# Attention and output projection of a streaming encoder layer run step by step in one stage

## The chip, the core and the metric

The program runs on one core of one Trainium2 chip. The metric is the device time of one execution in microseconds (us). The engines have their own instruction streams and meet through semaphores: TensorE (PE; PEld is its weight load), VectorE (DVE), ScalarE (ACT), GpSimd (POOL) and SyncE (SP), which issues nearly all DMAs.

## The reference

```python
u_a, v_a, z_a, q, k, v_b, z_b = _project(xp, w_in[l], ln_v_g[l], ln_v_b[l])   # 2048 frames, 1024 wide
a_out = _sgu_prompt(u_a, v_a, w_s, b_s)                # gated mixing in chunks of 128 frames
scores = einsum('bnqhd,bnkhd->bnhqk', qc, kb) * (HEAD_DIM_B ** -0.5) + bias     # 8 heads of 64
p = jax.nn.softmax(scores, axis=-1)                    # own chunk of 64 and the 8 before it
b_out = einsum('bnhqk,bnkhd->bnqhd', p, vb)
y = jnp.concatenate([a_out * jax.nn.silu(z_a), b_out * jax.nn.silu(z_b)], axis=-1)
out = jnp.einsum('bse,ed->bsd', y, w_out)
x = _layernorm(ALPHA * x + out, g, bb)
```

The same is done for 8 running streams of 16 new frames, whose keys and values begin with 128 cached rows.

## The kernel before

There are 2176 rows (16 tiles of 128 prompt rows, and one tile that holds the 16 rows of each of the 8 streams) and three stages, each with its own block of instructions, so that no engine begins a stage before all have ended the one before.

**Input projection** (`input_projection`). It makes all of q, k, v and the gates and stores them in HBM. Products in fp32 are made of parts: an operand is split in a high and a low part (fp32r), and high x high, high x low and low x high are added.

**Attention** (`attention`). The loop is over four pairs of heads, and inside it over the 16 query tiles t, so there are 64 steps. A tile sees `key_tiles(t)` = min(t, 4) + 1 key tiles. In a step `scores` (L996) multiplies q, whose high part lies in both halves of the partitions, by a k whose high part lies in partitions 0 to 63 and whose low part in 64 to 127, so that a matmul of 128 rows makes two of the products: for t of 4 and more, 2 heads x 2 halves of 320 keys x 2 parts = 8 matmuls. VectorE adds the bias and takes the minimum (`add_bias`, L921), ScalarE takes the exponential, VectorE divides by the sum (`normalise`, L928, L930); TensorE transposes the result (`turn`, L1006), ScalarE copies it out of PSUM (L872), TensorE multiplies by v two steps later (`weigh`, L1019), two heads in the two column halves of the array, and VectorE gates it (L940). An fp32 matmul that is no transpose shows as two. One pair's results go back to HBM in chunks of four tiles. Meanwhile GpSimd splits W_out, two of its eight column blocks for each pair (L854, L856).

**Output projection** (`output_projection`). For each tile y comes back from HBM, is split by ScalarE and VectorE (`low`, L1255), and TensorE makes two halves of 512 columns, 24 matmuls each (`project`, L1356). VectorE adds the residual of a half and takes its statistics (`residual`, L1264, L1267), then finishes the layer norm of the tile (`finish`: L1273, L1276, L1282), and SP stores it. The attention of one stream lies between the halves of two tiles (`stream`).

Each engine's order is as written; nothing reorders it. Four PSUM banks hold output halves, three the transposes.

Of the kernel before, what the change touches and what calls it, by code (L numbers as in the profile page):

```python
# [57 lines left out]
def hybrid_stream_step(nc, x, x_t, w_all, w_sgu, b_sgu, ln_v_g, ln_v_b, rel_rev, ln_g, ln_b,  # L58
                       cache_k, cache_v, y_out, v_all, k_tail, gv_out):
    f32, f32r = mybir.dt.float32, mybir.dt.float32r  # L60

    ctx = ExitStack()
    with ctx:
# [9 lines left out]
        s_y = dram("s_y", [2 * GRP, P, T])  # L73
# [3 lines left out]
        outer = ctx.enter_context(ExitStack())  # L77

        def sb(stack, name, shape, dt=f32):
            return stack.enter_context(nc.sbuf_tensor(name, shape, dt))  # L80


        ident = sb(outer, "ident", [P, P])
        big = sb(outer, "big", [P, T])
        par = sb(outer, "par", [P, 4 * 512])
        st_b = [sb(outer, f"st_b{s}", [P, 512]) for s in range(2)]
        bias_next = sb(outer, "bias_next", [P, 2 * WIN])
        wts = sb(outer, "wts", [P, GRP, P])
        minus_half = sb(outer, "minus_half", [P, 1])
        eps = sb(outer, "eps", [P, 1])  # L90
        qs = sb(outer, "qs", [P, GRP, P])
        ks = sb(outer, "ks", [P, GRP, P])

        bias_loaded = ctx.enter_context(nc.semaphore("bias_loaded"))
        st_b_stored = [ctx.enter_context(nc.semaphore(f"st_b_stored{s}")) for s in range(2)]
        input_projection(nc, x_t, w_all, w_sgu, b_sgu, ln_v_g, ln_v_b, rel_rev, s_gate, s_va, s_q, s_k, s_z, s_y,
                         s_rel, s_skew, v_all, k_tail, ident, big, par, bias_next, wts, minus_half, eps, qs, ks, st_b,
                         bias_loaded, st_b_stored)
        wo_h = sb(outer, "wo_h", [P, KC, D], f32r)
        wo_l = sb(outer, "wo_l", [P, KC, D], f32r)  # L100

        yh = [sb(outer, "yh0", [P, KC, P], f32r)]
        yl = [sb(outer, "yl0", [P, KC, P], f32r)]
        kt = sb(outer, "kt", [P, GRP, SKEYS])
        k_loaded = ctx.enter_context(nc.semaphore("k_loaded"))
        y_loaded = [ctx.enter_context(nc.semaphore(f"y_loaded{s}")) for s in range(2)]
        xt_loaded = [ctx.enter_context(nc.semaphore(f"xt_loaded{s}")) for s in range(2)]
        y_high = ctx.enter_context(nc.semaphore("y_high"))
        y_split = ctx.enter_context(nc.semaphore("y_split"))
        y_stored = [ctx.enter_context(nc.semaphore(f"y_stored{s}")) for s in range(2)]  # L110
        attention(nc, x, cache_k, w_all, s_q, s_k, s_z, s_y, s_skew, v_all, gv_out, ident, big, par, bias_next, wts,
                  minus_half, eps, bias_loaded, st_b, st_b_stored, wo_h, wo_l, yh, yl, y_loaded, xt_loaded,
                  y_high, y_split, y_stored, kt, k_loaded)
        output_projection(nc, x, ln_g, ln_b, cache_k, cache_v, s_z, s_y, s_skew, v_all, y_out, ident, big, par,
                          minus_half, eps, qs, ks, wo_h, wo_l, yh, yl, y_loaded, xt_loaded, y_high, y_split, y_stored, kt, k_loaded)


def input_projection(nc, x_t, w_all, w_sgu, b_sgu, ln_v_g, ln_v_b, rel_rev, s_gate, s_va, s_q, s_k, s_z, s_y,
                     s_rel, s_skew, v_all, k_tail, ident, big, par, bias_next, wts, minus_half, eps, qs, ks, st_b,
                     bias_loaded, st_b_stored):  # L120
# [8 lines left out]
    with ctx:  # L129
# [19 lines left out]
        kf = bias_next[:, 0:640]  # L149
# [64 lines left out]
        def _(sp):  # L214
# [69 lines left out]
            def store_k(p):  # L284
                sp.wait_ge(kf_full, p * 2 + 2)
                sp.dma_start(k_tail[p, :, :], kf).then_inc(kf_stored, 16)
# [37 lines left out]

# [348 lines left out]
def turned_banks(t):  # L673

    return -(-2 * key_tiles(t) // 4)


def attention(nc, x, cache_k, w_all, s_q, s_k, s_z, s_y, s_skew, v_all, gv_out, ident, big, par, bias_next, wts,
# [11 lines left out]
    with ctx:  # L690
# [37 lines left out]
        pv_done = sem("pv_done")  # L728
        y_ready = sem("y_ready")
        raw_o_loaded = [sem(f"raw_o_loaded{s}") for s in range(2)]  # L730
        wo_high = sem("wo_high")
        wo_done = sem("wo_done")


# [715 lines left out]
```

## Time and profile before

| what | us |
|---|---|
| runs shown: median (lowest to highest of 3) | 1170.11 (1166.11 to 1170.15) |
| the profiled execution, its own time | 1168.34 |
| its span, first to last instruction | 1166.3 |
| TensorE busy in the span | 1112.8 (95%) |
| VectorE / ScalarE / GpSimd busy | 508.5 / 331.5 / 93.4 |
| input projection, 0 to 704 | 704 |
| attention, 704 to 955.4 | 251.4 |
| output projection, 955.4 to the end | 210.9 |

The span is what the trace covers; about 2 us of the execution's time lie around it. A busy TensorE is not TensorE at its peak, because the ends of its matmuls are modelled: the start of one to the start of the next tells what one costs.

### The profile page before, as it was taken

Reading aid. Unit: us, or ns where it says so; the run is one execution under the profiler, and the core shown is the slowest. Engines: PE = TensorE matmul, PEld = TensorE weight load, DVE = VectorE, ACT = ScalarE, POOL = GpSimd, SP = SyncE. Lnnn points to the kernel's source line nnn. Section 1 sums busy time; section 2 is a strip of 40 time slices with the busy share of each in tenths; the row PEclk is TensorE's granted clock in tenths of the full one; section 3 lists DMA queues with packets and bytes.
Section 4 is the critical chain, followed back from the end, with each engine's and each line's share of the span. In section 5 each row is a group of like instructions: output and inputs, shape, how many; then the busy total and the mean of one; then the engine's idle time right before and its main releaser. Section 6 shows DMA issues by size and latency. Waiting matters only on the chain. (4 is left out here: it accounts for less than half of the span.)

```text
span 1166.3 us, 19127 instructions
## 1 busy us (share of the span) xinstructions
PE 1112.8 (95%) x6792; PEld 982.2 (84%) x6792; DVE 508.5 (44%) x1060; ACT 331.5 (28%) x690; POOL 93.4 (8%) x114
## 2 busy tenths in 40 slices
PE   6999999999999999999999995989898989999997
PEld 5999999999899999999999994878787877777775
DVE  4400112022222232222223225888888865665655
ACT  4411111111111111111111113768686761111110
POOL 0000000000000000000000010220202001111111
PEclk9999999999999999999999996999999999999999
DMA  8561111011342343244234339978787806545541
GB/s 275 184 193 64 55 38 56 26 66 43 120 155 81 109 148 115 93 139 144 76 109 152 110 97 226 272 193 197 188 197 179 198 29 201 164 127 158 161 135 72
DMA packets 127939, 155.81 MB, mean 134 GB/s; under 512 B 9097, under 2 KB 89121, under 8 KB 127905
## 3 DMA queue, kind: packets, MB, share of 16 engines
q1 hardware_dynamic: 123584, 139.63, 41.0%
q10 hardware_dynamic: 4320, 15.73, 4.2%
q8 instruction: 20, 0.33, 0.1%
q14 instruction: 15, 0.11, 0.0%
HBM read 101.56 MB, written 56.91 MB: 136 GB/s over the span
## 5 line engine op out<-in xcount | busy, mean ns | idle before, releaser
L601 PE MATMUL bank<-xh,wh 128*128 128x384 f32 (+1 forms) x1120 | 404.9, 362 | 9.4 <-DVE xl L487 7.9
L601 PE MATMUL bank<-xh,wl 128*128 128x384 f32 (+1 forms) x1120 | 401.1, 358 | 0.0
L601 PE MATMUL bank<-xl,wh 128*128 128x384 f32 (+1 forms) x1120 | 400.5, 358 | 0.0
L601 PEld LDWEIGHTS bank<-xh,wh 128*128 128x128 f32 x1120 | 211.0, 188 | 28.4 <-issue 9.1
L601 PEld LDWEIGHTS bank<-xh,wl 128*128 128x128 f32 x1120 | 210.8, 188 | 18.3
L601 PEld LDWEIGHTS bank<-xl,wh 128*128 128x128 f32 x1120 | 211.0, 188 | 17.5
L864 ACT ACTIVATE prob<-prob,low 128x640 f32<-128x640 f32 (+4 forms) x128 | 96.7, 756 | 66.2 <-DVE low L921 65.8
L1356 PE MATMUL out_ps<-wo_h,yh 128*128 128x512 f32 x272 | 109.5, 403 | 1.6 <-DVEq L1251 1.6
L1356 PE MATMUL out_ps<-wo_h,yl 128*128 128x512 f32 x272 | 106.3, 391 | 0.0
L1356 PE MATMUL out_ps<-wo_l,yh 128*128 128x512 f32 x272 | 106.1, 390 | 0.0
L514 DVE SCALAR_TENSOR_TENSOR st_b<-st_b,bank 128x384 f32<-128x384 f32 (+1 forms) x40 | 24.3, 607 | 181.0 <-ACT st_b L432 108.7
L1019 PE MATMUL o_ps<-pt,v 128*64 128x128 f32 x1120 | 77.5, 283 | 21.5 <-DVE st_b L940 14.4
L921 DVE CUSTOM_DVE_ANT_0 prob<-s_ps,bias 128x640 f32<-128x640 f32 (+4 forms) x128 | 90.0, 736 | 13.7 <-PE s_ps L996 10.6
L996 PE MATMUL s_ps<-k,q 128*128 128x320 f32 (+2 forms) x448 | 85.7, 331 | 8.3 <-DMA k<-s_k 8.2
L1019 PEld LDWEIGHTS o_ps<-pt,v 128*64 128x64 f32 x1120 | 61.7, 139 | 36.3 <-DVE st_b L940 16.8
L482 DVE TENSOR_TENSOR wl<-raw,wh 128x1024 fp32r<-128x1024 f32 x29 | 35.4, 1221 | 125.5 <-ACT wh L371 125.5
L567 DVE SCALAR_TENSOR_TENSOR st_b<-bank,st_a 128x384 fp32r<-128x384 f32 (+1 forms) x40 | 24.4, 611 | 144.2 <-ACT st_a L454 144.2
L930 DVE TENSOR_SCALAR prob<-prob,rden 128x640 f32<-128x640 f32 (+4 forms) x128 | 77.2, 603 | 4.5
L872 ACT ACTIVATE pt<-pt_ps 128x512 f32<-128x512 f32 (+1 forms) x168 | 75.8, 512 | 7.9 <-PE pt_ps L1006 7.8
L1006 PE MATMUL pt_ps<-ident,prob 128*128 128x128 f32 x560 | 77.6, 285 | 0.0
L996 PEld LDWEIGHTS s_ps<-k,q 128*128 128x128 f32 x448 | 68.8, 195 | 10.0 <-DMA k<-s_k 8.9
L1006 PEld LDWEIGHTS pt_ps<-ident,prob 128*128 128x128 f32 x560 | 62.4, 145 | 11.3 <-issue 11.3
(115 smaller groups left out, 818.0 us busy)
## 6 DMA issues: line engine op xcount, KB each, us to landing
raw<-w_all ACTq DMA_DIRECT2D x30, 512.0 KB, 3.3
q<-s_q SPq DMA_DIRECT2D x60, 256.0 KB, 6.0
par<-x SPq DMA_DIRECT2D x17, 512.0 KB, 3.3
big<-s_y SPq DMA_DIRECT2D x16, 512.0 KB, 5.3
y_out<-r SPq DMA_DIRECT2D x16, 512.0 KB, 3.1
k<-s_k SPq DMA_DIRECT2D x30, 256.0 KB, 7.2
big<-s_va SPq DMA_DIRECT2D x17, 256.0 KB, 3.3
big<-s_gate SPq DMA_DIRECT2D x17, 256.0 KB, 3.5
```

Source lines behind the costliest of these rows:

```text
L482: nc.vector.tensor_tensor(wl[s][:], raw[s][:], wh[s][:].bitcast(f32), ALU.subtract).then_inc(w_ready, 1)
L514: nc.vector.scalar_tensor_tensor(out=st, in0=st, scalar=1.0, in1=bank[c][:, 0:n], op0=ALU.add, op1=ALU.mult).then_inc(evac[c], 1)
L567: nc.vector.scalar_tensor_tensor(out=st_b[e % 2][:, 0:n].bitcast(f32r), in0=bank[c][:, 0:n], scalar=QSCALE if kind == "q" else 1.0, in1=st ...
L601: last = nc.tensor.matmul(bank[c][:, 0:width], w[s][:, kc, :], xx[:, kc, t0:t0 + width], start=kc == 0 and a == 0, stop=kc == KC - 1 and a ...
L864: nc.scalar.activation(prob[s][:, 0:n], prob[s][:, 0:n], ACT.Exp, bias=low[:, s:s + 1], scale=-1.0, accum_out=den[:, s:s + 1]).then_inc(ex ...
L872: nc.scalar.activation(pt[t % 2][:, 4 * e:4 * e + m, :], pt_ps[(BANKS[t] + e) % 3][:, 0:m, :], ACT.Copy).then_inc(pt_copied, 1)
L921: nc.vector.tensor_tensor_reduce(out=out, in0=src, in1=b, scale=1.0, scalar=MASKED, op0=ALU.add, op1=ALU.min, accum_out=low[:, s:s + 1]).t ...
L930: nc.vector.tensor_scalar(prob[s][:, 0:n], prob[s][:, 0:n], rden[:, s:s + 1], None, ALU.mult).then_inc(normed, 1)
L996: last = nc.tensor.matmul(s_ps[h][:, b, 0:m], q[:, h, part, t * P:(t + 1) * P], k[:, h, k0 + at:k0 + at + m], start=part == 0, stop=part == 1)
L1006: last = nc.tensor.transpose(pt_ps[(BANKS[t] + e) % 3][:, i - 4 * e, :], prob[(2 * t + h) % 4][:, b * P:(b + 1) * P], ident[:])
L1019: last = nc.tensor.matmul(o_ps[64 * h:64 * h + 64, 0:P], v[:, t + 1 - nk + b, 64 * h:64 * h + 64], pt[t % 2][:, 2 * b + h, :], start=b == ...
L1356: last = nc.tensor.matmul(out_ps[2 * s + h][:], y[s][:, c, :], w[:, c, 512 * h:512 * h + 512], start=c == 0 and a == 0, stop=c == KC - 1 a ...
```

## The change

Attention and output projection become one stage, `attention_and_output`. Its work is a list of 72 units: for each tile t the four pairs of heads, and after each of the first eight tiles one stream. Each engine goes through steps; in step s it does the first part of unit s and the last part of unit s - 1, and from step 6 on most steps also hold a quarter of an output tile: 12 matmuls of 512 columns into one PSUM bank.

```diff
+def unit_order():
+    units = []
+    for t in range(PTILES):
+        units += [("pair", t, p) for p in range(GRP)]
+        if t < SB:
+            units.append(("stream", t, None))
+    return units
...
+def gate_step(tile):
+
+    return PLACE["pair", tile, GRP - 1] + 2 if tile < PTILES else PLACE["stream", SB - 1, None] + 2
+
+
+def output_schedule(order):
+
+    split, quarters, ends = [], {}, []
+    for k, tile in enumerate(order):
+        at = max(gate_step(tile), split[-1] if split else 0, ends[k - 2] + 1 if k > 1 else 0)
+        start = max(at + 1, ends[-1] + 1 if ends else 0)
+        for j in range(4):
+            quarters[start + j] = (k, j // 2, j % 2)
+        split.append(at)
+        ends.append(start + 3)
+    return split, quarters, ends
...
+            load_wo(0)
+            load_wo(1)
...
+            for g in range(4, KC):
+                sp.wait_ge(wo_done, g - 1)
+                load_wo(g)
...
+            for step in range(STEPS):
+                for t in range(PTILES):
+                    if gate_step(t) == step:
+                        gate(t)
...
+                if step < NU:
+                    for h in range(heads_of(step)):
+                        normalise(step, h)
...
+                if step - 1 in ENDS and ENDS.index(step - 1) < EARLY:
+                    finish(ENDS.index(step - 1))
+                if step in QUARTERS and QUARTERS[step][2] == 1:
+                    n, h, _ = QUARTERS[step]
+                    residual(n, h)
...
+                for n in range(TILES):
+                    if SPLIT[n] == step:
...
+                        nc.vector.tensor_tensor(yl[n % 2][:], src, yh[n % 2][:].bitcast(f32),
+                                                ALU.subtract).then_inc(y_split, 1)
...
+                runs = key_runs(t)
+                for first, count, at in runs:
+                    for i, (a, c) in enumerate(((0, 0), (0, 1), (1, 0))):
+                        for h in range(2):
+                            rows = slice(HD * h, HD * h + HD)
+                            last = nc.tensor.matmul(s_ps[h][:, at:at + count * P], q[t % 2][rows, a * GRP + p, :],
+                                                    k[rows, c * GRP + p, first * P:(first + count) * P],
+                                                    start=i == 0, stop=i == 2)
...
+            def project(n, h, c0, c1):
+                if h == 0 and c0 == 0:
                     pe.wait_ge(y_split, n + 1)
...
+                if n == 0 and c0 == 0:
+                    pe.wait_ge(wo_done, KC // 2 * (h + 1))
...
+                groups = turned_groups(step - 1) if 1 <= step <= NU else 0
+                for e in range(min(2, groups)):
+                    turn(step - 1, e)
...
+                if step in QUARTERS:
+                    n, h, part = QUARTERS[step]
+                    project(n, h, 4 * part, 4 * part + 2)
+                if groups > 2:
+                    turn(step - 1, 2)
+                if step in QUARTERS:
+                    project(n, h, 4 * part + 2, 4 * part + 4)
+                if 1 <= step <= NU:
+                    weigh(step - 1)
```

The tables that this code makes: 81 steps. The first output tile is split in step 5 and projected in steps 6 to 9. For the tiles up to the eighth, the step with the first pair of the next tile (10, 15, ... 40) holds no quarter; in it VectorE gates one tile, finishes the one projected before and splits the next, whose first quarter is in the step that follows. From step 41 to 80 every step holds a quarter. The stream tile is the ninth.

`scores` now has a head's 64 rows of q and k in one half of the partitions: three products for each of two runs of keys, the two heads by turns, 12 matmuls for t of 4 and more (k is a ring of six tiles, so the runs are 384 and 256 columns, or 512 and 128 in four of twelve tiles). q, k, v and the gate come tile by tile for all heads (1 MB for q and k of one tile). The bias of all heads is loaded once. The eight blocks of W_out are loaded through the two buffers that later hold the layer norm's gain and offset.

The places of which the prediction speaks, first TensorE in a step of attention before (one pair of heads, t of 4 and more):

```order
L1019 MATMUL o_ps<-pt,v 64x128 x10
L1003 REGISTER_ALU
L1006 MATMUL pt_ps<-ident,prob 128x128 x4
L1003 REGISTER_ALU
L1006 MATMUL pt_ps<-ident,prob 128x128 x6
L993 REGISTER_ALU
L996 MATMUL s_ps<-k,q 128x320 x4
```

TensorE now, from the stream's products with its values in step 20 to the first matmuls of a quarter in the step after it (o_ps<-vc and vnew: the stream; L1320 turns the stream's result):

```order
L1302 MATMUL o_ps<-vc,pt 32x128 x4
L1302 MATMUL o_ps<-vnew,pt 32x128 x4
L1244 MATMUL s_ps<-k,q 128x384 x6
L1244 MATMUL s_ps<-k,q 128x256 x6
L1277 MATMUL pt_ps<-ident,prob 128x128 x8
L1320 MATMUL o_ps<-ident,so 128x128
L1334 MATMUL out_ps<-wo_h,yh 128x512
L1334 MATMUL out_ps<-wo_l,yh 128x512
L1334 MATMUL out_ps<-wo_h,yl 128x512
```

The output projection's matmuls moved from a stage of their own to behind the scores and transposes of each step.

VectorE before, in the output projection, for the second half of a tile:

```order
L1264 SCALAR_TENSOR_TENSOR r<-par,out_ps 128x512
L1267 BN_STATS stats_o<-r 128x6
L1271 REGISTER_ALU
L1273 BN_AGGR mv_o<-stats_o 128x2
L1275 REGISTER_ALU
L1276 SCALAR_TENSOR_TENSOR r<-r,mv_o,gain 128x1024
L1282 SCALAR_TENSOR_TENSOR r<-r,rstd_o,offset 128x1024
```

VectorE now, in such a step as 25 (first pair of a tile): the gate, bias and normalisation of two heads, the layer norm's two passes, and the split of the next output tile (yl).

```order
L1134 SCALAR_TENSOR_TENSOR big<-o_ps,z0 128x512
L1104 ISA prob1,low<-s_ps0,bias 128x640
L1104 ISA low 128x1
L1104 ISA prob2,low<-s_ps1,bias 128x640
L1104 ISA low 128x1
L1121 RECIPROCAL rden<-den 128x1
L1123 TENSOR_SCALAR prob1<-prob1,rden 128x640
L1121 RECIPROCAL rden<-den 128x1
L1123 TENSOR_SCALAR prob2<-prob2,rden 128x640
L1180 SCALAR_TENSOR_TENSOR par<-par,mv_o1,gain 128x1024
L1187 SCALAR_TENSOR_TENSOR par<-par,rstd_o1,offset 128x1024
L1226 TENSOR_TENSOR yl0<-big,yh0 128x1024
```

The two passes moved from behind the statistics of the same half into the next step, ahead of the split.

SP now, at the start of the stage (gain and offset are at first the two buffers of W_out's blocks):

```order
L868 DMA q0<-s_q 128x8x128
L869 DMA k<-s_k 128x8x128
L897 DMA bias<-s_skew 128x8x320
L868 DMA q1<-s_q 128x8x128
L869 DMA k<-s_k 128x8x128
L873 DMA v<-v_all 128x512
L876 DMA z0<-s_z 128x4x128
L886 DMA gain<-w_all 128x1024
L886 DMA offset<-w_all 128x1024
```

Before, SP loaded q, k, v and z of the first pair for all 16 tiles here, and then the first two blocks of W_out.

## Rows read from the trace of the kernel before

**Rows 1.** Windows: length, busy time of each engine (instructions), granted clock, DMA share, GB/s.
```profile
0.00:704.00 704.00, 689.77 (x3620) 631.48 (x3620) 174.66 (x259) 128.90 (x207) 35.40 (x60) 1.00 0.34 111
704.00:711.00 7.00, 1.09 (x4) 0.72 (x4) 4.22 (x8) 1.28 (x1) 0.74 (x2) 0.50 0.75 236
711.00:726.00 15.00, 10.76 (x48) 8.28 (x48) 9.05 (x35) 6.87 (x20) 1.27 (x1) 0.70 0.99 217
726.00:955.40 229.40, 209.48 (x2088) 184.34 (x2088) 195.34 (x548) 167.74 (x405) 28.16 (x16) 0.98 0.75 185
955.40:1158.70 203.30, 201.64 (x1032) 157.37 (x1032) 120.97 (x204) 26.69 (x57) 26.21 (x33) 1.00 0.46 146
1158.70:1166.30 7.60, 0.04 (x1) 0.00 (x0) 4.29 (x6) 0.00 (x0) 1.65 (x2) 0.83 0.19 70
```

**Rows 2.** Timeline of TensorE, a step of attention: start, length, what, count.
```profile
857.24 1.42 PE L996 MATMUL s_ps<-k,q 128*128 128x320 f32 x8
858.59 1.31 PE L1019 MATMUL o_ps<-pt,v 128*64 128x128 f32 x20
859.83 1.31 PE L1006 MATMUL pt_ps<-ident,prob 128*128 128x128 f32 x10
860.90 1.42 PE L996 MATMUL s_ps<-k,q 128*128 128x320 f32 x8
```

**Rows 3.** Chain that ended last, in the output projection: start, length, what, count.
```profile
1129.47 0.45 PE ss_ps L1365 x8
...
1138.60 0.71 PE so_ps L1378 x16
...
1142.39 16.36 PE out_ps L1356 x72
```

**Rows 4.** Timeline, matmuls of 384 columns, the first and the last of five.
```profile
699.72 0.33 PE L601 MATMUL bank<-xl,wh 128*128 128x384 f32 x1
...
700.41 0.34 PE L601 MATMUL bank<-xh,wl 128*128 128x384 f32 x1
```

**Rows 5.** Timeline, end of the wait for the first scores of attention.
```profile
711.07 2.82 PE L996 MATMUL s_ps<-k,q 128*128 128x128 f32 x8 [5.76 <-DMA k<-s_k]
```

**Rows 6.** Groups of GpSimd by form: count, busy, mean ns, idle before.
```profile
L856 POOL TENSOR_TENSOR wo_l<-raw_o,wo_h 128x1024 f32 x8 | 19.2, 2406 | 1.3 <-POOL wo_h L854 0.8 <-DMA raw_o<-w_all 0.5
L854 POOL CAST wo_h<-raw_o 128x1024 f32 x8 | 9.1, 1141 | 142.2 <-DMA raw_o<-w_all 142.2
```

**Rows 7.** DMA issues: count, size of one, median us from issue to landing.
```profile
raw<-w_all ACTq DMA_DIRECT2D x30, 512.0 KB, 3.3
raw_o<-w_all SPq DMA_DIRECT2D x8, 512.0 KB, 9.3
```

**Rows 8.** Timeline of VectorE in a step of attention.
```profile
865.54 0.82 DVE L921 CUSTOM_DVE_ANT_0 prob<-s_ps,bias 128x640 f32<-128x640 f32 x1
...
866.29 0.82 DVE L921 CUSTOM_DVE_ANT_0 prob<-s_ps,bias 128x640 f32<-128x640 f32 x1
...
868.37 0.55 DVE L930 TENSOR_SCALAR prob<-prob,rden 128x640 f32<-128x640 f32 x1
```

**Rows 9.** Groups of VectorE by form, output projection.
```profile
L1267 DVE BATCH_NORM_STATS2 stats_o<-r 128x6 f32<-128x512 f32 x34 | 23.6, 694 | 1.2
L1264 DVE SCALAR_TENSOR_TENSOR r<-par,out_ps 128x512 f32<-128x512 f32 x34 | 23.3, 685 | 62.5 <-PE out_ps L1356 62.5
L1276 DVE SCALAR_TENSOR_TENSOR r<-r,mv_o,gain 128x1024 f32<-128x1024 f32 x17 | 22.0, 1294 | 1.4
L1282 DVE SCALAR_TENSOR_TENSOR r<-r,rstd_o,offset 128x1024 f32<-128x1024 f32 x16 | 20.6, 1285 | 8.3 <-POOL rstd_o L1205 8.3
L1255 DVE TENSOR_TENSOR yl<-big,yh 128x1024 fp32r<-128x1024 f32 x15 | 18.4, 1225 | 0.8 <-ACT yh L1216 0.4
```

**Rows 10.** Groups of ScalarE by form: the exponential of one head, the copy of four transposes.
```profile
L864 ACT ACTIVATE prob<-prob,low 128x640 f32<-128x640 f32 x96 | 78.9, 823 | 46.1 <-DVE low L921 46.0
L872 ACT ACTIVATE pt<-pt_ps 128x512 f32<-128x512 f32 x112 | 60.0, 580 | 5.1 <-PE pt_ps L1006 5.1
```

More of the change, by code:

```diff
@@ L108, in hybrid_stream_step @@
[L108 to L115, printed above, removed]
+                         s_rel, s_skew, v_all, k_tail, ident, big, par, wts, minus_half, eps, qs, ks, st_b_stored)
@@ L148, in input_projection @@
         st_a = [sb(f"st_a{s}", [P, 512]) for s in range(2)]
-        kf = bias_next[:, 0:640]
+        st_b = [sb(f"st_b{s}", [P, 512]) for s in range(2)]
+        kf = sb("kf", [P, T - SEQ + KEEP])
+        far = sb("far", [P, 1])
         vt = sb("vt", [P, 512])
@@ new lines, with heads_of, turned_groups, before @@
+UNITS = unit_order()
+NU = len(UNITS)
+PLACE = {(kind, a, b): u for u, (kind, a, b) in enumerate(UNITS)}
+def heads_of(u):
+    return 2 if UNITS[u][0] == "pair" else 1
+def turned_groups(u):
+    kind, t, _ = UNITS[u]
+    return -(-2 * key_tiles(t) // 4) if kind == "pair" else 2
+def before(count):
+    out = [0]
+    for u in range(NU):
+        out.append(out[-1] + count(u))
+    return out
+HEADS_BEFORE = before(heads_of)
+GROUPS_BEFORE = before(turned_groups)
+STREAMS_BEFORE = before(lambda u: UNITS[u][0] == "stream")
@@ new lines, in output_order, with key_runs @@
+def output_order():
+    orders = [[*range(i), PTILES, *range(i, PTILES)] for i in range(TILES)]
+    return min(orders, key=lambda o: output_schedule(o)[2][-1])
+ORDER = output_order()
+SPLIT, QUARTERS, ENDS = output_schedule(ORDER)
+STEPS = max(ENDS[-1], NU + 1) + 1
+TAIL = 2
+KR = 6
+def key_runs(t):
+    if t == 2:
+        return [(0, 1, 0), (0, 3, P)]
+    if t < 4:
+        return [(0, t + 1, 0)]
+    first = (t - 4) % KR
+    n = min(5, KR - first)
+    n = 3 if n == 5 else n
+    return [(first, n, 512 - n * P), ((first + n) % KR, 5 - n, 512)]
@@ L1207, in _ @@
-            with pool.Fori(0, TILES) as n:
+                nc.gpsimd.tensor_tensor(rstd[n % 2][:], rstd[n % 2][:], minus_half[:], ALU.pow).then_inc(rstd_ready, 1)
+            for n in range(TILES):
                 root(n)
@@ L1336, in _ @@
-            with dve.Fori(0, SB - 1) as i:
-                step(i, False)
-            step(SB - 1, True)
-            for h in range(2):
-                residual(PTILES, 0, h, 16 * (SB + 1), 16 * (SB + 1))
-            finish(PTILES, 0, parts=2)
+                    ready = r_ready if n < EARLY else last_ready
+                    nc.vector.scalar_tensor_tensor(out=r[n % 2][:, at], in0=r[n % 2][:, at], scalar=rstd[n % 2][:],
+                                                   in1=offset[:, at], op0=ALU.mult, op1=ALU.add).then_inc(ready, 1)
```

1028 lines of the change are left out of this document (465 added, 563 removed).

## Prediction

> **What bounds the kernel now.** I read the windows first: the reader is to see three stages, and in the last two, 704 to 1158.7, that TensorE is the engine with hardly a gap, but that attention begins badly (1.1 us of matmuls in 7 us, a granted clock of 0.50, then 0.70) [rows 1]. The input projection is not touched, so all of the forecast is in the 454.7 us from 704 to the last matmul and the 7.6 us behind it.
>
> Then the timeline of one step of attention, for what a matmul costs from start to start [rows 2]. Ten transposes take 860.90 - 859.83 = 1.07 us, 0.107 each. The step takes 860.90 - 857.24 = 3.66, TensorE's own work. Output matmuls of 512 columns take 16.36 / 72 = 0.227 [rows 3], those of 384 (700.41 - 699.72) / 4 = 0.173 [rows 4]. On the line through these two, 320 columns cost 0.146, eight of them 1.17. `weigh`, 20 matmuls of 64 columns in pairs, takes 1.24 up to the next transpose; if a pair costs what a transpose does it is 1.07 to 1.09 of matmuls and 0.15 for the change between whole and divided array. 1.17 + 1.07 + 1.09 and two such changes are 3.63, the step that is seen. So I trust these prices.
>
> **The change: TensorE's own work.** The 816 output matmuls stay: 816 x 0.227 = 185.4. Transposes and `weigh` stay. `scores` is new: 12 matmuls of 64 rows, the two heads in the two halves of the array. No row shows this form, so I bound it. Below: both heads run at once, and a pair costs one matmul of its width, 3 x (0.173 + 0.119) = 0.88, or 3 x (0.227 + 0.107) = 1.00 where the runs are 512 and 128; on average 0.92. Above: nothing overlaps, twice that, 1.84. A transpose is only 128 columns wide, which by the slope of the 384 and 512 prices is 0.054 of streaming, yet it costs 0.107: I take that for the time to load 128 columns of weights. `weigh` loads only 64 for each half and gets two for 0.109. A pair of the new scores loads 128 for each head, so I take 2 x 0.107 = 0.214 for a pair, or its width if that is more: 1.30 a unit, against 1.17 before.
>
> The Trainium skill speaks for the lower end: TensorEngine Tiling (Array Packing), Key Properties, says that tiles of the array are independent and can load weights and multiply in parallel. No row here has two tiles that each load 128 columns, so it is the first rival below; by it a unit's scores would be 0.92 and not 1.30.
>
> A unit then costs 1.30 + 1.09 + 1.09 and three changes of the array (0.45) = 3.93, and with a quarter of an output tile (12 x 0.227 = 2.72) a step is **6.65**. Sum of TensorE's work: 48 units of this size 188.6; 16 of tiles 0 to 3, by the same prices 1.5, 2.0, 3.0 and 2.9, 37.6; output 185.4; eight streams at some 1.8 (0.45 + 0.71 [rows 3], transposes, changes) 14.5. Together 426, against the 454.7 in which it was done before: the weaving can win 28 at most, if it waits for less than that.
>
> **The start.** Step 8 waits for all eight blocks of W_out, and in front of it lie only seven small units, a stream and two quarters, 18.5 us of work. Before, W_out had the whole of attention. SP now issues q and k of two tiles (2.1 MB), the bias (1.31), v and z (0.52), and then the first block (0.52): 4.45 MB at the 217 to 236 GB/s of this stretch [rows 1] is 20 us, so it lands at 724. GpSimd takes 1.14 + 2.41 = 3.55 a block [rows 6], 28.4 for eight, and one product of 1.3 between. With two buffers each next load must take under 3.6: it takes 3.3 in a quiet queue, 9.3 in a busy one [rows 7], and twice 1.3 MB of other loads stand ahead (y and x of the first tiles; q, k and v of tile 2), 5.7 each of which I count 2 as seen. 724 + 28.4 + 1.3 + 4 = **758**; 750 if the queue is quiet, 766 if all loads are late. By then 54 us have passed for 18.5 of work. Then 3 us for the keys of stream 1, which SP issues only behind that wait, and 1 to 2 for a slower clock after the idling, as in [rows 5], where eight small matmuls took 2.82: the scores of step 10 end at 771.
>
> **The steps without a quarter (10, 15, ... 40).** VectorE's string here, from the end of the scores: both heads normalised after 868.37 + 0.55 - 865.54 = 3.4 [rows 8], the layer norm 1.29 + 1.29, the split 1.23 [rows 9]: 7.3. The first quarter of the next tile waits for that split. TensorE meanwhile has the stream's rest, the next scores (from 1.6, when both biases are added: 866.29 + 0.82 - 865.54) and the transposes (from 3.4): it is through at 4.3 and waits 3. With the two small waits ahead some 4 a tile. From there to the scores after next: 7.3 + 2.72 + 0.22 + 0.15 + 1.09 + 0.15 + 1.28 + 0.33 of latency = 13.3. The block of five steps is 13.3 + 6.65 + 5.6 (the stream's scores are short) + 6.65 = 32.2. For tiles 2 and 3, with fewer keys, it is 28 each. So the scores of step 40 end at 771 + 56 + 4 x 32.2 = 956.
>
> **The rest.** Steps 40 and 41 once more 13.3, then 29 steps of 6.65: 1162; the remains of steps 71 and 72 are 5.0 + 5.2; eight quarters alone 21.8: 1194. The end from the last matmul on is the same string as before, 7.6: a span of **1202**, and with the 2.0 around it 1204, against 1168.3 of the execution shown, which stands 1.8 under the median.
>
> Where the cover holds: in a step with quarter VectorE has 3.4 and one half's 0.69 + 0.69 [rows 9], and ScalarE, which copies between the two exponentials [rows 10], puts off the second head to some 4.8 from the scores; 6.2 of 6.65, so it costs nothing. In the steps from 45 on, where layer norm and split come together (8.6), it is 2 late for the next bias; the transposes that need it come only at 13.3, it is ready by 12.2. If this cover were gone, each tile would cost up to 2, 16 in all. The bias's copies at a new pair, the trips of y through HBM and the waits for a new pair's k go; they were part of the 454.7.
>
> **The rivals.** (1) The heads overlap whole, weights too (0.92 a unit): 48 x 0.38 and 2 less for the small tiles, 1204 - 20 = **1184**. For it, that `weigh` overlaps two halves; against it, the 0.107 of a transpose. The skill's page named above is of this mind. (2) They don't overlap: 48 x 0.54 + 3 more, **1233**; against it again `weigh`. (3) The weaving does what it is for: something stands ready for every wait. Then only the 426 count: 704 + 7 for the first load + 426 + 7.6 + 2.0 = **1147**, faster by 1.8%. Place: step 8 and the seven blocks; it decides when of the 64 us of waits in my sum under 28 are left, that is, if W_out were ready by some 722, or by 747 with the blocks' 25 gone too. GpSimd's 28.4 behind a first block at 724 speak against both. (4) The waits are larger: VectorE's string runs into the next step in most steps, or code without loops has to be loaded while it runs; 1 us in each of 32 late steps would be **1236**.
>
> **How the numbers follow.** About 0.5% (6 us) is what a measurement of this kernel can tell from no change. Chances: the sum as it stands 0.48, within 1192 to 1216 by the start's 16 us and the blocks' 25; rival 1 0.20; rival 2 0.12; rival 3, whole or by more than half, 0.10; rival 4 0.10. Below 1164 and thus faster: 0.08, from rival 3. Between 1164 and 1176: 0.08, 0.02 from rival 3 in part and 0.06 from rival 1 with an early start (1184 - 8). Slower: 0.84. The range 1176 to 1236 leaves out rival 3 and the far ends of 2 and 4.
>
> **What the profile will show.** Step 8's first output matmul between 750 and 766, released by GpSimd's wo_l, and TensorE at a low clock shortly before. Pairs of score matmuls 0.21 apart (0.12 to 0.17: rival 1; 0.3: rival 2). Seven waits of about 3 us of output matmuls for VectorE's yl, and none from step 45 on, with a step of 6.65. I would be wrong if W_out is there before TensorE, or if steps from 45 on wait for VectorE.

## The result: 1202.2 us, forecast 1204

| | us |
|---|---|
| changed kernel, median of 4 (lowest to highest) | 1202.22 (1201.62 to 1204.38) |
| kernel before, beside it | 1170.11 (1166.11 to 1170.15) |
| ratio, 95% interval | 1.0286 (1.0261 to 1.0312) |
| profiled span, after and before | 1200.7 and 1166.3 |

The kernel is slower by 2.9%, within the likeliest case. The parts of the sum were off in both directions, by up to 7 us, and nearly cancelled.

The windows of the changed kernel answer to [rows 1] (length, busy time of each engine with its instructions, granted clock, DMA share, GB/s):

```profile
711.00:726.00 15.00, 6.69 (x36) 4.71 (x36) 7.42 (x25) 3.17 (x14) 6.82 (x7) 0.50 1.11 323
726.00:760.00 34.00, 22.67 (x145) 14.84 (x144) 25.67 (x59) 9.38 (x31) 22.65 (x13) 0.72 0.72 240
760.00:771.00 11.00, 9.44 (x81) 6.57 (x81) 7.38 (x18) 4.88 (x13) 0.74 (x2) 0.90 0.68 201
771.00:956.00 185.00, 164.53 (x1317) 126.33 (x1319) 114.30 (x289) 77.48 (x187) 3.72 (x10) 0.93 0.36 107
956.00:1162.00 206.00, 202.27 (x1685) 161.37 (x1683) 150.15 (x328) 106.52 (x233) 5.94 (x16) 0.98 0.32 99
```

TensorE is dense from 956 on. Up to 760 it is busy a little over half of the time, much of it at the lower clock, and GpSimd and the DMA queues are the busy ones. From 771 to 956 some 20 us are idle, and the clock is 0.93 on average.

A late step, timeline of TensorE, beside [rows 2]:

```profile
1086.64 1.14 PE L1244 MATMUL s_ps<-k,q 64*128 64x384 f32 x12
1087.71 1.10 PE L1277 MATMUL pt_ps<-ident,prob 128*128 128x128 f32 x8
1088.56 0.48 PE L1334 MATMUL out_ps<-wo_h,yh 128*128 128x512 f32 x1
...
1091.76 1.31 PE L1312 MATMUL o_ps<-pt,v 128*64 128x128 f32 x20
1093.00 1.14 PE L1244 MATMUL s_ps<-k,q 64*128 64x384 f32 x12
```

Twelve score matmuls take 1087.71 - 1086.64 = 1.07 with a change of array mode, and the step takes 1093.00 - 1086.64 = 6.36; units whose runs are 512 and 128 columns take 1.17 to 1.23. In the records the two matmuls of a pair start 0.003 apart, and so do their weight loads; pairs follow one another at 0.17 (384 columns) and 0.117 (256): the price of one whole matmul of that width.

What TensorE waits for in the whole kernel (us, times, longest):

```profile
PE out_ps L1334 <- DVE yl L1226: 16.6, 7, 2.5
PE pt_ps L1277 <- DVE prob L1123: 10.4, 11, 2.2
...
PE s_ps L1256 <- DMA kt<-cache_k: 2.1, 1, 2.1
...
PE out_ps L1334 <- DVE par L1164: 1.7, 2, 0.9
```

The seven waits for yl stand where they were foreseen, in steps 11, 16, ... 41, and none from step 45 on. Of the others the forecast had the wait for the second stream's keys (kt) and the small waits ahead of each split (3.9 of the 10.4 for prob lie there); the rest was not in it.

One tile change (steps 30 and 31), timelines of VectorE and TensorE, beside [rows 8] and [rows 9]:

```profile
890.33 0.82 DVE L1104 CUSTOM_DVE_ANT_1 prob<-s_ps,bias 128x640 f32<-128x640 f32 x1 [0.19 <-PE s_ps L1244]
...
893.63 1.28 DVE L1180 SCALAR_TENSOR_TENSOR par<-par,mv_o,gain 128x1024 f32<-128x1024 f32 x1
894.95 1.28 DVE L1187 SCALAR_TENSOR_TENSOR par<-par,rstd_o,offset 128x1024 f32<-128x1024 f32 x1
896.15 1.22 DVE L1226 TENSOR_TENSOR yl<-big,yh 128x1024 fp32r<-128x1024 f32 x1
...
897.42 0.50 PE L1334 MATMUL out_ps<-wo_h,yh 128*128 128x512 f32 x1 [2.44 <-DVE yl L1226]
897.76 0.40 PE L1334 MATMUL out_ps<-wo_l,yh 128*128 128x512 f32 x1
897.99 0.39 PE L1334 MATMUL out_ps<-wo_h,yl 128*128 128x512 f32 x1
...
900.57 0.63 PE L1334 MATMUL out_ps<-wo_h,yl 128*128 128x512 f32 x1
900.99 0.63 PE L1334 MATMUL out_ps<-wo_h,yh 128*128 128x512 f32 x1
```

VectorE's string takes 7.1 from the first bias to the output matmul, as forecast. But behind the wait of 2.44 the matmuls start 0.23 apart for a microsecond, and then 0.42 apart. The windows show why (granted clock third from the end):

```profile
894.90:897.40 2.50, 0.08 (x1) 0.00 (x0) 2.46 (x4) 0.65 (x2) 0.00 (x0) 1.00 0.32 106
898.50:901.00 2.50, 2.50 (x9) 1.92 (x8) 1.43 (x6) 1.62 (x5) 0.00 (x0) 0.50 0.87 310
902.00:906.00 4.00, 4.00 (x44) 3.36 (x43) 1.18 (x3) 0.70 (x2) 0.00 (x0) 1.00 0.43 131
```

The first row is the wait. In the second TensorE is busy throughout, and yet the granted clock is 0.50, 1.2 GHz: it fell behind the idling. In the third it is back at 2.4. In or behind six of the seven waits the clock falls so; at the first of them, in step 11, it was low already.

The start, timelines of VectorE, GpSimd and TensorE:

```profile
726.14 2.32 DVE L1123 TENSOR_SCALAR prob<-prob,rden 128x128 f32<-128x128 f32 x1
...
751.26 2.33 DVE L1123 TENSOR_SCALAR prob<-prob,rden 128x256 f32<-128x256 f32 x1
...
756.11 0.35 DVE L1123 TENSOR_SCALAR prob<-prob,rden 128x256 f32<-128x256 f32 x1
...
726.04 2.34 POOL L1003 TENSOR_TENSOR wo_l<-offset,wo_h 128x1024 fp32r<-128x1024 f32 x1
...
751.09 2.35 POOL L1003 TENSOR_TENSOR wo_l<-offset,wo_h 128x1024 fp32r<-128x1024 f32 x1
...
753.64 0.66 PE L1277 MATMUL pt_ps<-ident,prob 128*128 128x128 f32 x4 [1.17 <-DVE prob L1123]
754.33 0.47 PE L1334 MATMUL out_ps<-wo_h,yh 128*128 128x512 f32 x1
```

W_out is split by 753.44, and step 8's first output matmul starts at 754.33, in the range given for it. But it is not wo_l that TensorE waits for just then. It waits for the transposes' operand, and that is late because one normalising instruction of VectorE takes 2.33 instead of the 0.35 of the third line: it begins 0.17 behind the start of GpSimd's last wo_l subtraction and ends 0.15 behind its end (0.10 and 0.08 at 726.14). Nine such instructions take 0.9 to 2.33.

### The profile page after: what moved, and what is told of

Read it like the earlier page. It is cut to its first block and busy times, and to the rows that moved or that the text cites. A ratio compares the mean times of both kernels' runs of the same rounds, so it can differ in the third digit from the quotient of the medians.

```text
span 1200.7 us, 18219 instructions
## 1 busy us (share of the span) xinstructions
PE 1126.3 (94%) x7040; PEld 970.3 (81%) x7040; DVE 498.9 (42%) x1002; ACT 334.4 (28%) x689; POOL 80.5 (7%) x118
## 5 line engine op out<-in xcount | busy, mean ns | idle before, releaser
L1334 PE MATMUL out_ps<-wo_h,yh 128*128 128x512 f32 x264 | 118.8, 450 | 18.3 <-DVE yl L1226 16.6
L1031 ACT ACTIVATE pt<-pt_ps 128x512 f32<-128x512 f32 (+1 forms) x168 | 82.3, 524 | 191.3 <-PE pt_ps L1277 188.5
L1039 ACT ACTIVATE prob<-prob,low 128x640 f32<-128x640 f32 (+3 forms) x136 | 101.1, 744 | 38.5 <-DVE low L1104 38.5
L1334 PE MATMUL out_ps<-wo_l,yh 128*128 128x512 f32 x264 | 108.8, 412 | 0.0
L1104 DVE CUSTOM_DVE_ANT_1 prob<-s_ps,bias 128x640 f32<-128x640 f32 (+1 forms) x112 | 85.5, 801 | 37.2 <-PE s_ps L1244 36.9
L1277 PE MATMUL pt_ps<-ident,prob 128*128 128x128 f32 x560 | 86.2, 286 | 10.4 <-DVE prob L1123 10.4
L1277 PEld LDWEIGHTS pt_ps<-ident,prob 128*128 128x128 f32 x560 | 65.1, 145 | 31.0 <-DVE prob L1123 13.1
L1123 DVE TENSOR_SCALAR prob<-prob,rden 128x640 f32<-128x640 f32 (+4 forms) x136 | 83.0, 610 | 4.8
L1312 PEld LDWEIGHTS o_ps<-pt,v 128*64 128x64 f32 x1120 | 60.6, 138 | 26.2 <-issue 20.2
L1244 PE MATMUL s_ps<-k,q 64*128 64x256 f32 (+3 forms) x696 | 72.2, 338 | 6.7 <-DMA k<-s_k 4.7
L1334 PEld LDWEIGHTS out_ps<-wo_h,yh 128*128 128x128 f32 x264 | 52.5, 199 | 29.0 <-DVE yl L1226 18.6
```

The lines of the kernel that those rows point to most:

```text
L1031: nc.scalar.activation(pt[u % 2][:, 4 * e:4 * e + m, :], pt_ps[group % 2][:, 0:m, :], ACT.Copy).then_inc(pt_copied, 1)
L1039: nc.scalar.activation(prob[s][:, 0:n], prob[s][:, 0:n], ACT.Exp, bias=low[:, s:s + 1], scale=-1.0, accum_out=den[:, s:s + 1]).then_inc(ex ...
L1104: nc.vector.tensor_tensor_reduce(out=out, in0=src, in1=b, scale=1.0, scalar=MASKED, op0=ALU.add, op1=ALU.min, accum_out=low[:, s:s + 1]).t ...
L1123: nc.vector.tensor_scalar(prob[s][:, lo:n], prob[s][:, lo:n], rden[:, s:s + 1], None, ALU.mult).then_inc(normed, 1)
L1244: last = nc.tensor.matmul(s_ps[h][:, at:at + count * P], q[t % 2][rows, a * GRP + p, :], k[rows, c * GRP + p, first * P:(first + count) * ...
L1277: last = nc.tensor.transpose(pt_ps[group % 2][:, i - 4 * e, :], prob[slot(u, h)][:, lo + b * P:lo + (b + 1) * P], ident[:])
```

## The experiments

The kernel before took 1165.4 to 1167.0 (medians) beside these runs. The changed kernels scatter by 1 to 5 us from their lowest to their highest, and they are compared with each other by their times. The changed kernel itself was timed when the kernel before took 1170.1, 3 to 5 more than beside these runs, so a difference against it is sure to some 3 us only. The traces narrow that: from the first matmul of the woven stage to its last, in the profiled executions, e1 is 14.6 shorter than the changed kernel, e2 8.9, e6 20.2 and e9 13.0 shorter, e3 15.3 longer; e4 and e5 are 1.3 and 0.6 longer.

| run | us, median (lowest to highest) | ratio to the kernel before, 95% |
|---|---|---|
| e1_split_first | 1186.00 (1185.68 to 1187.49) | 1.0169 (1.0144 to 1.0194) |
| e2_fill | 1192.56 (1190.92 to 1192.89) | 1.0222 (1.0196 to 1.0248) |
| e3_heads_apart | 1216.45 (1215.93 to 1218.37) | 1.0437 (1.0410 to 1.0463) |
| e4_scale_on_act | 1202.55 (1202.04 to 1203.50) | 1.0314 (1.0289 to 1.0340) |
| e5_wo_in_place | 1201.56 (1199.71 to 1203.10) | 1.0299 (1.0267 to 1.0332) |
| e6_norm_later | 1182.13 (1181.01 to 1182.72) | 1.0136 (1.0105 to 1.0167) |
| e7_all | 1179.18 (1178.62 to 1181.53) | 1.0115 (1.0091 to 1.0139) |
| e8_lag | 1183.60 (1182.36 to 1186.14) | 1.0142 (1.0115 to 1.0168) |
| e9_no_wo | 1188.85 (1187.91 to 1190.53) | 1.0187 (1.0157 to 1.0217) |
| e11_loads | 1166.11 (1163.96 to 1168.62) | 1.0005 (0.9989 to 1.0020) |

### The tile changes

**e1_split_first.** VectorE's loop only:

```diff
+                for n in range(TILES):
+                    if SPLIT[n] == step:
...
+                        nc.vector.tensor_tensor(yl[n % 2][:], src, yh[n % 2][:].bitcast(f32),
+                                                ALU.subtract).then_inc(y_split, 1)
                 if step - 1 in ENDS and ENDS.index(step - 1) < EARLY:
                     finish(ENDS.index(step - 1))
...
-                for n in range(TILES):
-                    if SPLIT[n] == step:
...
```

> VectorE splits the next tile ahead of finishing the layer norm of the last one; nothing else. In the changed kernel TensorE waits 16.6 us in 7 waits for yl, and behind each the output matmuls start 0.43 apart instead of 0.227 for a while (granted clock 0.53 in such a stretch). Theory (the layer norm in front of the split makes the wait, and the wait makes the clock fall): of each wait 0.3 is left, 14 us less, and the clock stays up, some 1.5 us more for each of 7: 1202 becomes 1174 to 1180. Rival (the low clock has another cause than this wait): 14 us less only, 1187 to 1190, with spacings of 0.43 still there. Rival (the layer norm, now behind, is late for the next bias): less than 5 us gained.

Measured: 16.2 us less (14.6 by the trace). The waits of TensorE from 772 to 960:

```profile
PE o_ps L1312 <- ACT pt L1031: 5.5, 5, 1.3
...
PE o_ps L1312 <- DVE ysamp L1155: 2.6, 2, 1.3
...
PE out_ps L1334 <- DVE yl L1217: 1.7, 6, 0.6
```

The waits for yl are almost gone, 16.6 before, and the granted clock of 771 to 956 rose from 0.93 to 0.99. Some 8 us came back as waits of `weigh`: the layer norm, now behind the split, puts off the next step's bias. The time lies between the theory and the first rival because of that.

**e2_fill.** Ahead of the wait for yl, for the second to eighth output tile:

```diff
+                if h == 0 and c0 == 0 and 0 < n < 8:
+                    pe.wait_ge(out_read, 2 * n)
+                    for _ in range(10):
+                        nc.tensor.matmul(out_bank(2 * n), wo_h[:, 0, 0:P], wo_h[:, 0, 0:512], start=True, stop=True)
```

> Ten more matmuls of 512 columns, with a result that is overwritten, stand ahead of the first quarter of the second to eighth output tile, where TensorE waits for yl: 70 x 0.227 = 15.9 us of useless work in 16.6 us of waits; VectorE's order is as in the changed kernel. Theory (the clock falls because TensorE idles): the spacings of 0.43 go and the kernel gets faster with more work, by some 1.5 us a tile, 1190 to 1194. Rival (the low clock has nothing to do with the idling): the time stays, 1201 to 1206. Rival (the wait was already shorter than the fill in some tiles): up to 4 us slower than either.

Measured: 9.7 us less with 70 more matmuls, 1.4 a tile. The same place in its timeline of TensorE:

```profile
892.04 2.57 PE L1326 MATMUL out_ps<-wo_h 128*128 128x512 f32 x10
894.74 0.50 PE L1338 MATMUL out_ps<-wo_h,yh 128*128 128x512 f32 x1
...
897.16 0.40 PE L1338 MATMUL out_ps<-wo_h,yh 128*128 128x512 f32 x1
897.40 0.39 PE L1338 MATMUL out_ps<-wo_l,yh 128*128 128x512 f32 x1
897.62 0.40 PE L1338 MATMUL out_ps<-wo_h,yl 128*128 128x512 f32 x1
```

VectorE's order is as before, but the matmuls behind keep 0.23. The clock's fall comes from the idling; it costs 1.4 beside a wait of 2.4. In steps 11 and 26 the clock was low already when the useless matmuls began; in the other five it stays at 2.4 GHz.

**e6_norm_later.** The layer norm of a tile two steps behind its last half, in the step of the next tile's first quarter:

```diff
-                if step - 1 in ENDS and ENDS.index(step - 1) < EARLY:
-                    finish(ENDS.index(step - 1))
+                if step - 2 in ENDS and ENDS.index(step - 2) < EARLY:
+                    finish(ENDS.index(step - 2))
```

> VectorE finishes the layer norm of a tile two steps behind its last half instead of one: it leaves the short step of the tile change, where the next split stands, and goes into the step of the next tile's first quarter; nothing else. Theory (what makes a tile change dear is 2.6 us of layer norm in a step that has no output matmuls; behind the split, 1186, it still made the next step's bias late, which showed as waits for pt and for the gated stream, 8.1 us in 7): waits for yl and those go, the granted clock from 771 to 956 is 0.99: 1176 to 1182. Rival (the 8.1 us come from the short step itself): as with the split ahead, 1184 to 1187. Rival (6.0 us of VectorE in a step of 6.36 are too much): slower than 1187.

Measured: 20.1 us less. TensorE from 771 to 956:

```profile
771.00:956.00 185.00, 175.91 (x1483) 136.03 (x1482) 133.59 (x329) 90.82 (x215) 4.46 (x12) 0.99 0.39 120
```

11.4 more busy than in the changed kernel, at 0.99. e1's new waits for pt and ysamp are gone. By the marks in the traces steps 10 to 42 take 180.9 (207.0 in the changed kernel): the two passes of the layer norm in the step without a quarter cost 26 us there, 16.6 as waits for yl and, by e2, 9.7 by the clock. In the late steps the new place costs something: steps 42 to 71 take 189.8 (185.7 in the changed kernel), where the layer norm now meets a residual in one step; with the late ones put back, in the last run below, they take 186.3.

### The scores

**e3_heads_apart.** The loop over the two heads outside that over runs and products:

```diff
+                for h in range(2):
+                    rows = slice(HD * h, HD * h + HD)
+                    for first, count, at in runs:
+                        for i, (a, c) in enumerate(((0, 0), (0, 1), (1, 0))):
```

> The twelve score matmuls of a unit in another order: all six of one head, then all six of the other, so that neighbours lie in the same half of the array. In the changed kernel the twelve take 0.87 to 0.97 from the first start to the last. Theory (neighbours in the two row halves run at once, weights too, so a pair costs one matmul of its width): without neighbours in different halves a unit takes 6 x (0.173 + 0.119) = 1.75, 0.8 more in 48 units and some 0.3 to 0.5 in 16 small ones: 40 to 46 us slower, 1242 to 1248. Rival (a matmul of 64 rows is simply cheaper, and the halves don't overlap): no change, 1202.

Measured: 14.2 us more, a third of what the theory gave. A late step's timeline of TensorE:

```profile
1095.76 1.60 PE L1244 MATMUL s_ps<-k,q 64*128 64x384 f32 x12
1097.29 1.09 PE L1277 MATMUL pt_ps<-ident,prob 128*128 128x128 f32 x8
```

1.53 a unit against 1.07. Alternating the heads is worth 0.46, so the halves do overlap. Without any overlap the unit would take some 1.9 by the theory's prices and the change of mode, so in this order nearly half of the overlap survives. Steps 42 to 71 are 11.9 longer than in the changed kernel, steps 10 to 42 only 1.9. In the records a fourth matmul of 384 columns starts 0.007 behind the third, and ahead of the first of 256; a head has only three of 384, so it is the second head's, started before three that are written ahead of it. The group of score matmuls that have begun by 1096.38 (`--lines`, window 1095.77 to 1096.38) has four of 384 columns and none of 256:

```profile
L1244 PE MATMUL s_ps<-k,q 64*128 64x384 f32 x4 | 0.9, 385 | 0.0
```

### The start

**e4_scale_on_act.** In steps 0 to 8 ScalarE multiplies by the reciprocal:

```diff
+                if step <= 8:
+                    for h in range(heads_of(step)):
...
+                        act.wait_ge(rden_ready, HEADS_BEFORE[step] + h + 1)
+                        nc.scalar.activation(prob[s][:, lo:n], prob[s][:, lo:n], ACT.Copy,
+                                             scale=rden[:, s:s + 1]).then_inc(normed, 1)
```

> In steps 0 to 8 ScalarE and not VectorE multiplies by the reciprocal of the sum. In the changed kernel nine of these VectorE instructions take up to 2.33 instead of 0.29 to 0.43, each from just behind the start of one of GpSimd's subtractions for wo_l to just behind its end. Theory (VectorE is held by GpSimd's subtraction, both reading SBUF): early steps get shorter by up to 2 us each, and step 8 now comes early and waits for the last wo_l: W_out still ends at 750 to 753, so the time falls by 0 to 4 us only, 1198 to 1202, with a wait of TensorE for wo_l in the trace. Rival (the early steps are slow by TensorE's low clock and the chain through the engines alone): the steps keep their length of about 4.5 us, no wait for wo_l, 1202 to 1205.

Measured: no change in time, and a wait that was not there. Timeline of TensorE:

```profile
746.93 0.62 PE L1254 MATMUL s_ps<-k,q 64*128 64x256 f32 x6
747.48 0.66 PE L1287 MATMUL pt_ps<-ident,prob 128*128 128x128 f32 x4
751.71 0.80 PE L1344 MATMUL out_ps<-wo_h,yh 128*128 128x512 f32 x1 [3.57 <-POOL wo_l L1003]
```

Step 8 begins 4.9 earlier (751.86 in the changed kernel; 1.5 of it because the stage itself began earlier in this execution) and gives it back to wo_l. Both hold the start, by the same GpSimd instructions. The hold goes both ways here. Timelines of VectorE and GpSimd:

```profile
734.53 2.25 DVE L1236 TENSOR_TENSOR yl<-big,yh 128x1024 fp32r<-128x1024 f32 x1 [1.58 <-ACT yh L1077]
...
735.95 1.73 POOL L1001 CAST wo_h<-gain 128x1024 fp32r<-128x1024 f32 x1 [0.25 <-DMA gain<-w_all]
```

VectorE's split, begun while a wo_l subtraction ran to 735.70, takes 2.25 and not 1.22; GpSimd's next cast, begun inside it, takes 1.73 and not 1.04.

**e5_wo_in_place.** No GpSimd for W_out. ScalarE and VectorE, at the end of steps 2 to 7 (`WHEN` stands for the table {2: [0], 3: [1], 4: [2, 3], 5: [4], 6: [5], 7: [6, 7]}):

```diff
+                for g in WHEN.get(step, []):
...
+                    act.wait_ge(wo_loaded[g], 16)
+                    nc.scalar.activation(wo_h[at], wo_raw[at], ACT.Copy).then_inc(wo_high, 1)
...
+                    dve.wait_ge(wo_high, g + 1)
+                    nc.vector.tensor_tensor(wo_l[at], wo_raw[at], wo_h[at].bitcast(f32),
+                                            ALU.subtract).then_inc(wo_done, 1)
```

> W_out without GpSimd: its eight blocks are loaded at once into the place that their low part will have, ScalarE makes the high part (1.04 a block) and VectorE the low part (1.22), in steps 2 to 7; the rest is the changed kernel. Theory (the pace of GpSimd's split holds the start, as a wait for wo_l where VectorE is free of it, and otherwise by holding VectorE): no normalising instruction above 1 us, step 8 begins at 738 to 745 instead of 752, 7 to 13 us less, 1189 to 1195. Rival (the small units' chain through the engines at a low clock sets the pace, or the loads from HBM): step 8 at 748 or later, 1198 to 1203.

The theory failed: step 8 began at 753.0. No normalising instruction is above 0.56 now, but the DMA engines are busy for longer than before:

```profile
711.00:726.00 15.00, 8.51 (x44) 5.68 (x44) 7.10 (x32) 5.18 (x19) 2.50 (x4) 0.50 1.03 273
726.00:760.00 34.00, 22.45 (x142) 15.04 (x143) 21.00 (x61) 15.30 (x35) 0.00 (x0) 0.70 0.90 259
```

(second last column, 0.72 in the changed kernel from 726 to 760). In step 4 ScalarE stands 3.0 us before the third block of W_out, with the next step's copies queued behind. VectorE's low parts of that block and the next stand behind ScalarE's, and its gate of the first tile behind them: it ends at 737.03, and the stream's products with its values, for which TensorE has waited 5.8, start at 737.14. So I take the loads for the third hold; no run changes them alone. Putting ScalarE and VectorE in their way was my own doing.

**e9_no_wo.** W_out neither loaded nor split, the unit matrix in its place from the start.

```diff
-            load_wo(0)
-            load_wo(1)
...
-            for g in range(1, KC):
-                split_wo(g)
...
+            nc.scalar.activation(wo_h[:].rearrange("p k (a b) -> p (k a) b", b=P), same, ACT.Copy).then_inc(wo_done, 4)
...
+            nc.vector.tensor_copy(wo_l[:].rearrange("p k (a b) -> p (k a) b", b=P), same).then_inc(wo_done, 4)
```

> W_out is neither loaded nor split: in its place two copies of the unit matrix fill the parts of W_out at the very start, on ScalarE and VectorE while they have nothing else to do (this leaves out W_out, 4.2 MB of loads and 27 us of GpSimd); the rest is the changed kernel. It measures what W_out costs at the start in all its ways together: the wait for it, GpSimd's hold on VectorE, its share of the loads. Theory (these are three holds of about one length, so that taking one alone gives nothing): step 8 begins at 736 to 742 instead of 752, 10 to 16 us less, 1186 to 1192. Rival (the chain of the small units through the engines at the low clock sets the pace): step 8 at 748 or later, 1197 to 1202.

Measured: 13.4 us less, step 8 at 743.2, step 10 at 752.0 (764.3 in the changed kernel). That is all that W_out costs at the start; the rival, step 8 at 748 or later without it, fails. With e6's 20 it would make 1169: the kernel before.

### Versions

**e7_all.** e5 and e6 together, GpSimd's root ahead of its wait for the bias, and:

```diff
+            for p in range(GRP):
+                near = skewed(s_skew, slice(2 * p, 2 * p + 2), P, WIN - P, WIN)[:, :, WIN - NEAR:WIN]
...
+                sp.dma_start(bias[:, at].rearrange("p (h j) -> p h j", h=2), near).then_inc(bias_loaded[p], 16)
```

> Both of these edits, and at the start GpSimd takes the root for the frames' statistics ahead of its wait for the bias, and the bias comes in four loads by pair of heads, each with its own semaphore, so that the first step does not wait for all 1.3 MB. Theory (start and tile changes are separate losses and add up): 1202 less 7 to 13, less 20 to 26, less 3 to 6 for the first steps: 1157 to 1172, level with the kernel before or up to 1% faster. Rival (the start is held by the loads from HBM whatever the engines do): only the tile changes count, 1175 to 1182.

Measured: 3 less than e6, no more than the rival gives. Step 1 began at 711.9 instead of 718.2 (717.3 in e6), but steps 1 and 5 lost most of that again: a wait for v of 4.2, and one of 7.3 for VectorE's gate, which stands as in e5 behind the third block of W_out, for which ScalarE waited 4.4. Step 6 began 1.0 earlier than in e6, step 10 2.4 earlier.

**e8_lag.** W_out a block a step, loads in another order, outputs later:

```diff
-        start = max(at + 1, ends[-1] + 1 if ends else 0)
+        if k > 8:
+            at += 2
+        start = max(at + 2, ends[-1] + 1) if ends else at + 3
```

> The version that the runs so far point to: the outputs begin two steps later (first quarter in step 8) and later ones a step behind the tile change, the layer norm of the first eight tiles two steps behind their last half, of the later ones as in the changed kernel, with the split of those two steps ahead; W_out by ScalarE and VectorE a block a step from step 3 on, loads in the order of need, the bias in four loads, the root first. Theory (W_out is then no longer waited for, nothing of VectorE's is in front of a split that is waited for, late steps have 6.36 again where the later layer norm had made them 6.5): 1182 less 4 to 8 at the start, 4 in the late steps, 1 to 3 in the tile changes: 1166 to 1174, level with the kernel before. Rival (loads from HBM hold the start in any order): 1173 to 1178.

Neither: 1183.6, no faster than e6. Step 8 began at 739.9, and then TensorE stood still:

```profile
PE s_ps L1263 <- DMA kt<-cache_k: 6.6, 1, 6.6
```

SP issues the second stream's keys behind W_out and behind q, k and v of the third tile. The waits for pt from 772 to 960 are 8.2; that this is the split, which now meets a residual in one step, was not tried alone.

**e11_loads.** The outputs' start from the second tile on is the changed kernel's again. The loads behind step 5's scores:

```diff
+        start = max(at + 1, ends[-1] + 1) if ends else at + 3
...
+            sp.wait_ge(scored, HEADS_BEFORE[PLACE["pair", 1, 0]])
+            load_keys(1)
+            load_z(1)
+            load_x(0)
+            sp.wait_ge(weighed, PLACE["pair", 1, 0])
+            load_values(1)
+            load_qk(2)
+            load_v(2)
...
-                if step - 1 in ENDS and ENDS.index(step - 1) < EARLY:
-                    finish(ENDS.index(step - 1))
+                for n in range(EARLY):
+                    if ENDS[n] + (2 if n < 8 else 1) == step:
+                        finish(n)
```

> The version before, with two things put right that its trace showed: the loads of the second stream's keys and values, for which TensorE waited 6.6 us, are issued ahead of the third tile's q and k, and of tile 0 the q and k of the first pair of heads come first; and the outputs from the second tile on stand again where the changed kernel has them (a step behind the tile change), with the layer norm of the first eight two steps behind their last half and of the later ones one. Theory (the start is held by the order in which 14 MB come from HBM, and the order can be mended): step 10 begins at 745 to 753 with two quarters done, against 764 with four, 4 to 9 us less than 1182 there and 4 less in the late steps: 1167 to 1174. Rival (the loads hold the start in any order): step 10 at 757 or later, 1175 to 1182. Faster than the kernel before, below 1160, by neither.

Measured: 1166.1, level with the kernel before (1165.4). Step 10 began at 749.3, with two quarters done.

```profile
726.00:760.00 34.00, 28.82 (x198) 20.26 (x200) 26.82 (x73) 20.06 (x45) 0.00 (x0) 0.76 1.10 309
760.00:771.00 11.00, 11.00 (x92) 8.56 (x88) 6.66 (x23) 4.55 (x12) 0.75 (x2) 1.00 0.14 45
771.00:956.00 185.00, 175.27 (x1499) 135.04 (x1496) 133.07 (x318) 90.69 (x211) 6.07 (x14) 1.00 0.41 124
```

The loads fill the queues at 309 GB/s up to 760, and TensorE has hardly a gap behind that. Up to step 10 the outputs stand where the version before has them, and there step 10 began at 758.2: 8.9 us by the order of the loads, and the steps in which W_out's blocks are split.

## Why the prediction was right, and where its terms were off

By its own steps, in us, from the marks in the trace (a unit's scores end some 1.1 behind their start):

| step of the sum | forecast | measured |
|---|---|---|
| scores of step 10 end | 771 | 765.3 |
| steps 10 to 40 | 185 | 191.5 |
| steps 40 to 42 | 13.3 | 15.5 |
| 29 late steps | 192.9 | 185.7 |
| from there to the last matmul | 32 | 35.0 |

-5.7, +6.5, +2.2, -7.2 and +3.0: together -1.2. The causes were mostly foreseen; that so little is left of their errors is luck.

**The scores.** The term was mis-sized: 1.30 taken. Measured, with one change of array mode, are 1.07 for runs of 384 and 256 columns and 1.17 to 1.23 for 512 and 128; less the 0.15 that the prediction has for the change that is 0.92 and 1.02 to 1.08, close above its lower bounds of 0.88 and 1.00. The pair's price is its width, and the weights of both heads load beside each other (starts 0.003 apart). The Trainium skill, TensorEngine Tiling (Array Packing), Key Properties, says that different tiles load and multiply in parallel; by that rule a unit is 0.92 on average, and the trace agrees to some 0.05. Taking the price of a transpose for it was the wrong row. The first rival had the right price and still the wrong time (1184), since the losses below took it back.

**The start.** GpSimd's pace was right: first block at 720.3 (724 forecast), the last at 753.44, inside 750 to 766. That it is the cause was half of the truth. The same instructions hold VectorE, and the loads come next. Taking away the hold on VectorE (e4) or GpSimd's split (e5) alone gives nothing; W_out in all its ways costs 13.4 (e9). What the bias and the stream's keys cost was not measured apart.

**The tile changes.** The mechanism held: VectorE's string is 7.1 (7.3 forecast), and there are seven waits, six of 2.4 and one of 1.9 (3 forecast). Missing was what the wait does to the clock, 1.4 a tile (e2), so that the blocks are longer than forecast although their scores are cheaper. The prediction had counted a slower clock at the start and none here. The 25 that it gave the blocks come out as 26 (e6, steps 10 to 42), but of other parts than it counted: 16.6 of waits for yl, and the rest, some 10, is the clock.

**The late steps.** As forecast, nothing of VectorE's is waited for in them. At 6.36 (6.40 on average) a step is what an attention step and a quarter took apart, 3.66 + 2.72 [rows 2, 3]. So where both stages were dense already the weaving has nothing to give here.

**The end.** Quarters alone waited 1.7 in two for VectorE to read the one output bank (`par`, L1164); before, four banks served. The sum had left this out; it is 1.7 of the 3.0.

**The rivals.** The third, faster by weaving, was not reached: with both losses mended, the first of them in part, the kernel comes to 1166.1, not 1147. It decided, as stated, on step 8 and the seven blocks. What holds the remaining 19 was not taken apart; step 10 still begins at 749.3 in e11. The fourth, VectorE late in most steps or a load of code, shows in no wait of the late steps.

## What to carry to other kernels

In this kernel weaving two stages could win back the waits that they had, and nothing else: count those first, for here they were 28 us in 455 by the forecast's prices, and the seams of the woven stage cost 26 at the tile changes and 13 at W_out. At a seam look at what stands in front of the instruction that is waited for: moving two instructions of VectorE by one step was worth 20 us. And where taking one hold away moves nothing, look for the next: here GpSimd's split, its hold on VectorE and, as far as the waits tell, the loads held the same start.

## What the hardware showed that I had not expected

**VectorE held by GpSimd.** While GpSimd runs an instruction of the split on SBUF, VectorE's multiplication by a scalar from SBUF to SBUF takes up to 2.33 (0.29 to 0.35 free for 128 to 256 columns), to the end of GpSimd's. The subtraction holds it for longest; behind the cast it took 0.43 to 0.70 at 128 columns and ended 0.08 behind the cast's end. Instructions of VectorE in the same stretches that read PSUM are not held (the bias of 256 columns 0.41 to 0.43, as when free), nor are reciprocals of one column (0.15 to 0.17). With ScalarE doing the early multiplications, or GpSimd without the split, none of VectorE's is above 0.56 (e4, e5). In e4 other instructions of VectorE were held instead: the split above, and a copy of 64 columns, 1.84 against 0.19. The Trainium skill, SBUF — State Buffer, SBUF: two separate sides, says that VectorE's two-port modes and GpSimd share a port pair as an exclusive lock for a whole instruction; the trace agrees with the lock. The trace of the kernel before had it as well, which I overlooked (timeline of VectorE and GpSimd):

```profile
749.43 2.48 DVE L930 TENSOR_SCALAR prob<-prob,rden 128x640 f32<-128x640 f32 x1
...
749.14 2.41 POOL L856 TENSOR_TENSOR wo_l<-raw_o,wo_h 128x1024 f32 x1 [0.17 <-POOL wo_h L854]
```

**A short wait costs a second time, in the clock.** Behind waits of 2.4 us TensorE ran for a while at 1.2 GHz; 2.6 us of useless matmuls in their place kept 2.4 GHz in five of seven tile changes and made the kernel 9.7 us faster.

**TensorE leaves the written order** where the array's other half is free: with all of one head's score matmuls written first, a unit takes 1.53 and not twice 0.92 (e3). That each engine's order is as written, with nothing reordering it, is thus not true of these matmuls.
